# A hybrid retention and S5 encoder on eight cores: weight casts and VectorE side steps placed elsewhere

## The edit

Six things, all a matter of order and of which engine does the work; what is computed stays the same.

- Casts (`pool_norm`): that of `u` is issued behind the third tile of the first norm instead of ahead of the first; those of head 0 behind tiles 9, 11 and 13; those of heads 1 to 3 and of V behind the whole norm and the copies of `EB`.
- In the first sequence ScalarE evicts all V tiles; VectorE took the odd ones. The keys (`K` in `act_ret`) stay with ScalarE, both halves, as before.
- GpSimd clears `BD` as a whole at the start; VectorE cleared its halves in `dve_far`.
- `scan_ops` and `sum_ops` give side steps to the slots 1, 2, 3, where the gates are projected, and fewer to the slots from 10 on. Of the 41 steps of `dve_sums`, 7 instead of 10 slots of the last round hold one.
- The scan takes 2 steps per tile in the third norm instead of 1.5 on average, none with the last four transposes of the second sequence's `u` stage.
- The lag product and the taps stand one to three tiles later in the `u` stage of the first sequence (`FAR_U`, `FAR_M`).

```diff
+GATES = {1: 2, 2: 1, 3: 1}
 def scan_ops(s, hh, n):
     if s == 1:
         if hh == 0:
             return 1 if n >= 5 and n % 2 == 1 else 0
-        if hh == 1:
-            return 1 if n in SIDE and n < 18 else 0
-        if hh == 2:
-            return 1 if n in SIDE else 0
-        return (1 if hh == 3 else 2) if n >= 10 else 0
+        if hh < 4:
+            return GATES.get(n, 1 if n >= 16 else 0)
+        return GATES.get(n, 2 if n >= 10 else 0)
     if s == 2:
         if hh == 0:
-            return 1 if n >= 9 and n % 2 == 1 else 0
-        return 1 if hh == 1 and n >= 14 else 0
+            return 1 if n >= 7 and n % 2 == 1 else 0
+        return GATES.get(n, 1 if n in (16, 17) else 0) if hh == 1 else 0
 def sum_ops(hh, n):
     if hh == 0:
         return 1 if n >= 12 else 0
-    if hh == 3:
-        return 1 if n >= 14 else 0
-    return 1 if n >= (10 if hh == 4 else 11) else 0
+    return GATES.get(n, 1 if n >= (14, 14, 18, 17)[hh - 1] else 0)
-FAR_U = {7: 0, 8: 1, 9: 2, 10: 3, 12: 4, 13: 5, 15: 6}
-FAR_M = {5: 7}
+FAR_U = {9: 0, 10: 1, 11: 2, 12: 3, 13: 4, 15: 5}
+FAR_M = {4: 6, 6: 7}
...
             for key, v in cvals.items():
                 gpsimd.memset(cst[:, key:key + 1], float(v)).then_inc(*c_pool("cst", key))
-            convert_in(gpsimd, cv_u(0), UNIT_U, 2048, 512)
+            for i in range(2):
+                gpsimd.memset(BD[i], 0.0).then_inc(*c_pool("bd", i))
...
         def pool_norm(gpsimd, s):
             for i in range(0 if s == 0 else AHEAD, 16):
                 rstd(gpsimd, a_ss[s, i], g_rs(s, i), 0, i)
                 if s == 0:
-                    if 1 <= i < 13:
-                        h, part = divmod(i - 1, 3)
...
+                    if i == 2:
+                        convert_in(gpsimd, cv_u(0), UNIT_U, 2048, 512)
+                    if i in (9, 11, 13):
+                        convert_head(gpsimd, 0, (i - 9) // 2)
             if s == 0:
-                convert_in(gpsimd, cv_v(0), UNIT_V, 1536, 512)
                 gpsimd.wait_ge(*c_dve["pw"])
...
+                for h in range(1, 4):
+                    for part in range(3):
+                        convert_head(gpsimd, h, part)
+                convert_in(gpsimd, cv_v(0), UNIT_V, 1536, 512)
                 gpsimd.dma_start(out=wO, in_=w_out_d).then_inc(*cv_o(0))
...
-                if i >= 3 and i % 2 == 1:
+                if i >= 3 and (s == 0 or i % 2 == 1):
                     t = i - 3
                     scalar.wait_ge(*p_v[s, t])
                     scalar.activation(out=V[:, t, :], in_=pbf(2 + t % 2), func=AF.Copy).then_inc(*a_V(s, t))
...
+            vector.wait_ge(*c_pool["bd", 1])
-                    chained(vector, ops.memset(B[other, :, ds], 0.0))
...
         def dve_norm(vector, s):
             if s == 0:
-                for _ in range(5):
+                for _ in range(3):
                     next(small)
...
-                if 0 <= i - 2 < 16 and (i - 2) % 2 == 1:
+                if s > 0 and 0 <= i - 2 < 16 and (i - 2) % 2 == 1:
                     vector.wait_ge(*p_v[s, i - 2])
...
                 if s == 2 and 2 <= i < 16:
-                    scan_next(vector, 2 - i % 2)
+                    scan_next(vector, 2)
...
-                if s == 1:
-                    scan_next(vector, 1)
...
-                if s == 0 and t == 6:
+                if s == 0 and t == 8:
                     pe_lag(tensor)
```

More of the change, by code:

```diff
@@ L382, in emit @@
         st_tap, st_wide = [sig("st_tap%d" % i, 16) for i in range(2)], sig("st_wide", 16)
-        p_lag, st_lag, l_wvf = sig("p_lag"), sig("st_lag", 16), sig("l_wvf", 16)
+        st_lag, l_wvf = sig("st_lag", 16), sig("l_wvf", 16)
         l_nm, l_xt = sig("l_nm", 16), [sig("l_xt%d" % i, 16) for i in range(NX)]
@@ L766, in convert_in, with convert_head @@
             gpsimd.dma_start(out=wI_unit(off, ncols), in_=w_in_cols(c0, ncols)).then_inc(*done)
+        def convert_head(gpsimd, h, part):
+            if part == 0:
+                convert_in(gpsimd, cv_h[h](0), unit_g(h), 1024 + h * 128, 128)
+            elif part == 1:
+                convert_in(gpsimd, cv_h[h](1), unit_q(1, h), 512 + h * 128, 128)
+            else:
+                convert_in(gpsimd, cv_h[h](2), unit_q(0, h), h * 128, 128)
         def pool_norm(gpsimd, s):
@@ L1390, in dve_far @@
             yield
-            for d, H, other in ((0, H0, H1), (1, H1, H0)):
+            vector.wait_ge(*c_pool["bd", 1])
+            for d, H in ((0, H0), (1, H1)):
                 ds = slice(d * 16, d * 16 + 16)
                 for B, BB in zip(BD, (BBr, BBi)):
-                    chained(vector, ops.memset(B[other, :, ds], 0.0))
-                    chained(vector, ops.tensor_copy(out=B[H, :, ds], in_=BB[H, :, :]))
+                    chained(vector, ops.tensor_copy(out=B[H, :, ds], in_=BB[H, :, :]), *(("bd",) if d and B is BD[1] else ()))
                 yield
@@ L1426, in dve_far @@
                 if q == 0:
-                    vector.wait_ge(*p_lag[0])
+                    vector.wait_ge(*p_tap["lag"])
                     tt(lagst[0:16, :, :].rearrange("p g c -> p (g c)"), pbf(tap_bank(3))[0:16, :], diagD[0:16, :, :].rearrange("p g c -> p (g c)"), ALU.add, "lag0")
@@ L1786, in pe_lag @@
                 inst = tensor.matmul(out, lhsT=BBi[:, g, :], rhs=Cn_[:, g, :], start=False, stop=True)
-            inst.then_inc(*p_lag(0))
+            inst.then_inc(*p_tap("lag"))
         def pe_taps(tensor, q):
             tensor.wait_ge(*c_far["C", q, 1])
+            if q == 0:
+                tensor.wait_ge(*c_dve["bd"])
             for gp in range(2):
@@ L1839, in pe_norm @@
                     if t >= 2:
-                        tensor.wait_ge(*done_by(a_V, v_V, t)[s, t - 2])
+                        tensor.wait_ge(*norm_by(a_V, v_V, s, t - 2))
                     for kt in range(8):
@@ L1855, in transposes @@
                     tensor.wait_ge(*norm_by(a_UJ, v_UJ, s, 7))
-                    tensor.wait_ge(*a_V[s, 14])
-                    tensor.wait_ge(*v_V[s, 15])
+                    tensor.wait_ge(*norm_by(a_V, v_V, s, 14))
+                    tensor.wait_ge(*norm_by(a_V, v_V, s, 15))
                 if m == 4:
```

## The computation

```python
D_MODEL = 1024; SEQ = 2048; DEPTH = 1; RET_HEADS = 4; RET_HEAD_DIM = 128
SSM_GROUPS = 32; SSM_STATE = 64; D_FF = 2816            # 8 + 16 sequences

def _trunk(x, ...):
    h = _rms_norm(x, norm_mix)
    q, k, v, g, u = jnp.split(h @ w_in, [512, 1024, 1536, 2048], axis=-1)
    ret = _retention(q, k, v, g, ret_gn_gain)           # rotary, decay gamma^|n-m|, both directions
    ssm = _s5(u, lam_re, lam_im, log_dt, b_re, b_im, c_re, c_im, d_skip, glu_w, glu_b)
    x = x + jnp.concatenate([ret, ssm], axis=-1) @ w_out
    h = _rms_norm(x, norm_ffn)
    x = x + _conv_ffn(h, w_up, conv_w, conv_b, w_down)  # gelu(gate) * val after a width-3 conv
    return _rms_norm(x, norm_final)
# _s5: x_t = A x_(t-1) + B u_t for each group, forward and backward (associative scan),
#      y = C x + D u, then gelu and a sigmoid gate
```

## Baseline

| | us |
|---|---|
| time, median of 3 runs (2652.71 to 2831.47) | 2655.94 |
| the profiled execution's own time | 2648.06 |
| its span, core 2, the slowest (cores: 2636.4 to 2646.5) | 2646.5 |
| TensorE busy (90% of the span) | 2380.0 |
| VectorE busy (68%) | 1804.9 |
| ScalarE busy (48%) | 1270.0 |
| GpSimd busy (34%) | 896.4 |

### Profiler output for the unedited kernel

How to read it: one execution, slowest core, us unless ns; L and a number is a source line. 1 busy time by engine, 2 the same in 40 slices (tenths; PEclk the granted TensorE clock), 3 DMA queues, 4 the chain that set the end, 5 groups by cost and what they waited for, 6 DMA issues and landing times.

```text
span 2646.5 us, 39539 instructions; the slowest of 8 cores (2636.4 to 2646.5 us)
## 1 busy us (share of the span) xinstructions
PE 2380.0 (90%) x12744; PEld 1183.6 (45%) x12744; DVE 1804.9 (68%) x2371; ACT 1270.0 (48%) x1931; POOL 896.4 (34%) x962
## 2 busy tenths in 40 slices
PE   3798769876898699999999999999999999999998
PEld 1444336433554354444444544444444544444443
DVE  7667766777777545886797456976896356745752
ACT  4555554465446655551454355542552545533541
POOL 4207641476236521331232122331331113312330
PEclk9899979998999799999999999999999999999999
DMA  9822046686647384522423774414216765223212
GB/s 207 135 103 68 33 144 163 155 113 97 195 153 99 124 262 172 199 71 89 159 69 136 241 249 157 153 68 163 103 50 215 229 217 183 80 80 112 72 49 96
DMA packets 122375, 361.31 MB, mean 137 GB/s; under 512 B 22640, under 2 KB 52976, under 8 KB 107632
## 3 DMA queue, kind: packets, MB, share of 16 engines
q1 hardware_dynamic: 84336, 333.62, 37.5%
q0 software_dynamic: 37840, 25.17, 8.6%
HBM read 299.53 MB, written 112.71 MB: 156 GB/s over the span
## 4 chain that ended last, share of the span: by engine, by line
PE 74%; DVE 10%; issue 6%; ACT 5%; DMA 4%; POOL 1%; DVEq 0%; SPq 0%; ACTq 0%; POOLq 0%
PE ph L2152 31%; PE ph L2137 17%; PE ph L2102 6%; PE ph L1952 5%; PE ph L1873 3%; PE ph L1842 2%; PE ph L2085 1%; DVE big L1433 1%; DMA big<-x 1%; ACT big L1076 1%; DVE big L1598 1%; DMA big<-wU_s 1%; PE ph L1913 1%; DVE big L1626 1%; DVE big L1617 1%
## 5 line engine op out<-in xcount | busy, mean ns | idle before, releaser
L2152 PE MATMUL ph<-big 128*128 128x512 bf16 x4224 | 919.4, 381 | 15.9 <-DMA big<-wU_s 10.4
L2152 PEld LDWEIGHTS ph<-big 128*128 128x128 bf16 x4224 | 414.2, 98 | 520.0 <-issue 26.7
L2137 PE MATMUL ph<-big 128*128 128x512 bf16 x2112 | 457.0, 379 | 0.2 <-POOL big L884 0.2
L1749 DVE SCALAR_TENSOR_TENSOR big<-ph,big 128x1023 f32<-128x1023 f32 x264 | 338.1, 1281 | 143.2 <-ACT big L1196 85.3
L2137 PEld LDWEIGHTS ph<-big 128*128 128x128 bf16 x2112 | 206.6, 98 | 249.6 <-issue 0.9
L1952 PE MATMUL ph<-big 128*128 128x512 bf16 x1152 | 279.3, 389 | 20.7 <-DVE big L1598 18.3
L875 POOL TENSOR_TENSOR big<-big 128x1023 bf16<-128x1023 f32 x66 | 155.8, 2361 | 338.9 <-ACT big L1171 338.9
L795 POOL TENSOR_SCALAR big<-big 128x1 f32<-128x1 f32 x144 | 53.2, 370 | 624.3 <-ACT big L1178 376.3
L842 POOL TENSOR_TENSOR big<-big 128x512 bf16<-128x512 f32 x96 | 138.8, 1447 | 316.8 <-DVE big L1598 316.6
L1178 ACT ACTIVATE big<-big 128x1024 bf16<-128x1024 f32 x48 | 50.7, 1057 | 351.9 <-DVE big L1732 351.9
L1598 DVE TENSOR_TENSOR big<-ph,big 128x512 f32<-128x512 f32 x192 | 128.5, 683 | 81.8 <-ACT big L1057 66.4
(11 more groups left out here) (181 smaller groups left out, 3364.0 us busy)
## 6 DMA issues: line engine op xcount, KB each, us to landing
big<-wU_s SPq DMA_DIRECT2D x66, 1024.0 KB, 4.9
big<-x SPq DMA_DIRECT2D x96, 512.0 KB, 6.2
x_s<-big SPq DMA_DIRECT2D x48, 512.0 KB, 3.5
big<-x_s SPq DMA_DIRECT2D x48, 512.0 KB, 3.4
y<-big SPq DMA_DIRECT2D x48, 512.0 KB, 2.6
big<-wD_s SPq DMA_DIRECT2D x3, 5632.0 KB, 25.5
big<-s5far_s SPq DMA_DIRECT2D x6, 2048.0 KB, 10.9
big<-sx_s SPq DMA_DIRECT2D x6, 2048.0 KB, 9.9
```

The lines of the kernel that those rows point to most:

```text
L1749: vector.scalar_tensor_tensor(out=A_[:, vg, p + 1:p + 1 + n], in0=z[:, 0:n], scalar=cw[:, ch, 0:1], in1=A_[:, vg, p + 1:p + 1 + n], op0=AL ...
L2137: inst = tensor.matmul(pbf(down_bank(i) + hf), lhsT=lhsT, rhs=wdn[:, c, hf * 512:(hf + 1) * 512], start=c == 0, stop=c == NCT - 1)
L2152: inst = tensor.matmul(ph[u % 2 * 2 + vg][:, hf * 512:(hf + 1) * 512], lhsT=wup[n % NWU][:, kt, vg, (c % 2) * 128:(c % 2 + 1) * 128], rhs= ...
```

## Measured

Change in run time: +0.35%.

| | before | after |
|---|---|---|
| time, median, us (six runs each, 2647.95 to 2831.47 and 2659.64 to 2750.55) | 2651.3 | 2662.24 |
| ratio after / before | | 1.0035, 95% interval 1.0023 to 1.0048 |
| profiled execution's own time, us | 2648.06 | 2659.64 |
| its span on the slowest core, us | 2646.5 (core 2) | 2657.7 (core 7) |

A forecast was written before the change was run, and what follows sets the result against it. The prediction took DMA to feed the first norm, with ScalarE setting the pace after the change. It summed 2656 - 17 (norm) - 4 (tail) - 2 (gates' slots) = 2633 us, between 2612 and 2651.

The forecast's parts named there:

- S5 stage: The `u` stage behind the first norm, a chain of VectorE products that starts when the norm ends.
- Taking nine casts out of the norm frees 22 us of DMA time, of which 17 count.: First sequence's norm: moving 2.25 MB of head casts out frees about 22 us; ScalarE then sets the pace, so 17 count.
- The 37.6 us for which TensorE waited for tiles: First norm: TensorE's wait for the sixteen normalised tiles, cited for the claim that DMA feeds this stage.
- The S5 stage moves forward but does not get shorter.: First sequence, behind the norm: the chain of VectorE products starts earlier but keeps its length.
- its sentence on the slower side: Deferred casts hold back double-buffered stores: eight buffers 5 us late cost 40 us, 2673 us; slower by over 2%: 2%.
- a load that took 28.3 us beside the casts: A 256 KB load with the queues full, cited for the risk that deferred casts hold back stores.
- the price of the casts, 9.8 us of all sixteen engines per MB: First 110 us: the software queue, carrying weight casts, takes 66.9 us for 6.82 MB, 9.8 us per MB.
- Fewer products in the tail give 4 us, the gates' slots 2.: First sequence's tail: seven state-sum products instead of ten save 4 us; side steps in gates' slots save 2 over two sequences.
- The scan's extra steps in the third norm: Third norm: the scan's seven extra steps are short; no time was counted for them.
- The sum: Whole kernel: 2656 - 17 - 4 - 2 = 2633 us, 23 us gained.

## Review

### Why the prediction was wrong

The forecast was 2633 us, 0.9% faster; measured were 2662.24, 0.35% slower (1.0035, interval 1.0023 to 1.0048).

**The main cause** is that the deferred casts were not free where they went. Nine casts of head weights were put ahead of that of V and of the copies of two more matrices, which stood there before, and together they filled the queues from the end of the first norm to about 152 us (to about 124 before), right where the S5 stage stores its far products and taps through two staging buffers each. A 512 KB store, which lands in 3 us on free queues, landed after 33.4 us; ScalarE stood 22.9 us behind it, VectorE 16.1 us behind ScalarE, TensorE 15.5 us behind them. The stage took 98.8 us on the median core instead of 77.2 and gave back twice what the norm had gained. Issuing the same casts and copies at other times, in a kernel with the lag product at its old place, took the ratio from 1.0028 to 0.9933 (2636.02 us), and the heads started at 163.3 us instead of 186.6. Which of them would have had to move was not tried.

Point by point:

- *Taking nine casts out of the norm frees 22 us of DMA time, of which 17 count.* This step failed. The norm became 10.9 us shorter on the median core, but 10.5 of these lie before the first matmul of V, which started at 23.6 us instead of 34.1. That is the work of another move, which the forecast did not price: the cast of `u` was no longer issued beside the load of V's own weights, and that load took 13.9 us instead of 24.4. From the first to the last matmul of V it took 63.9 us, before the change 64.3, although the software queue's share of these 64 us fell from 72.3% to 25.5% (on the slowest cores). With the casts of the input weights put back where they were V started at 35.3 us and took 67.3; with the lag product back too, 34.2 and 64.0. So the nine casts were worth some 3 us at most. No run moved the cast of `u` alone. The 37.6 us for which TensorE waited for tiles do not show a stage short of DMA either: 19.0 of them are the start of the kernel, before there is a tile. What sets the pace of the 16 tiles was not isolated.
- *The S5 stage moves forward but does not get shorter.* This step failed too, and it cost the forecast its sign: the stage got longer, by 21.6 us. The forecast had the danger in its sentence on the slower side, with 40 us, and dismissed it because each buffer had two rounds of time. Two rounds are some 14 us (before the change VectorE came to the last product of the second, third and fourth set at 126.0, 133.0 and 139.7 us); the store needed 33.4. The forecast had read a load that took 28.3 us beside the casts, and that is the figure to hold against the 14. It also had the price of the casts, 9.8 us of all sixteen engines per MB, and never added up all that now stands behind the norm: by that figure the nine casts of heads, V and the two matrices, 6.03 MB, are some 59 us of full queues, beginning at 88 us. The first store is issued at 118.8.
- *The later place of the lag product was not priced.* VectorE makes its second set of products only after the lag has come back from TensorE. With the lag two tiles later VectorE waited 9.8 us for it. In the changed kernel that wait is hidden by the stalled stores: with the lag alone put back the time stayed (ratio 1.0028) and the stage took 99.4 us, 98.8 in the changed kernel. With the casts of the input weights alone put back the stage took 85.1 us and VectorE waited 15.3 us, 6.7 of them for a stop of TensorE within the lag product whose cause is not shown; the norm ended 15.1 us later than in the changed kernel, and the time stayed too (1.0032). With both put back the stage took 77.9 us, the ratio was 0.9984, and the heads started at 176.1 us, as before the change. So the later lag cost some 7 us with the queues full. With the deferred casts kept away from the stores it cost little: 78.6 us with the lag late, 76.2 with it early.
- *Fewer products in the tail give 4 us, the gates' slots 2.* The tail gave 4.9 us and the second sequence's `u` stage 4.0. The tail's ten products stood one to a slot, not two as the forecast has it, but three fewer make the same 5 us. The slots cost more than the tail gave. Slots 2 and 3 hold gates, but from slot 2 on they hold the retention state too, one step of VectorE per slot, and TensorE waited 9.0 us for those steps. The first heads took 155.1 us instead of 146.3. With the old slots for these products alone they took 146.2, the tail 52.2 (47.6 with the new slots), and the second heads started 4.2 us earlier. In the time itself that is not resolved (1.0009, interval 0.9982 to 1.0036). In the second sequence, where the scan steps moved in the same way, the heads took 141.3 us instead of 143.0. The scan's extra steps in the third norm were short, as forecast: V took 52.2 us there, 52.3 before.
- *The sum.* On the median core, to the start of the second heads: norm -10.9, `u` stage +21.6, heads +8.8, tail -4.9, second norm +1.4, second `u` stage -4.0, together +12.0 us, against -23 in the forecast.

That all these transfers share one set of engines is also what the Trainium skill says, in "DMA: Bandwidth & Descriptors", section "Issuing engines are not separate DMA queues": which engine starts a DMA changes nothing of where it runs, and transfers interleave. The traces agree: SyncE's stores and loads slowed down beside GpSimd's casts, 33.4 us against 3.0.

### What to carry to other kernels

Before a bulk transfer is moved off a stage, ask whether it paces that stage: here nine casts less left its tiles as slow as they were, and one cast less beside the load that everything waited for gave 10.5 us. A transfer that is moved needs a place, and the price of that place is read in two numbers: how long the queues will be full (here 10 us per MB cast), and how long the small transfers issued in that time may take before a double buffer runs dry. Putting it behind one stage only names the next victim; first the stores of the S5 stage, then, with the casts later still, the loads of the next heads' weights (31.6 us of waits). And when two causes stand side by side, undoing either alone may show nothing in the time (1.0028 and 1.0032 here, with both undone 0.9984): look at the stages, and take both away before either is acquitted.

### What the runs showed of the hardware

- Casts from DRAM to DRAM were dear: 6.03 MB (counted as written) took 55.2% of the sixteen engines over 110 us, 10.1 us per MB, while the plain transfers of the same stretch moved 7.71 MB in 21.8%, 3.1 us per MB. Packets under 512 B were 11,424 of 15,156 there, and all queues together moved 114 to 134 GB/s while they were full. The transfers with large rows came cheaper than those of head weights: 3.65 MB in 1134 packets took 27.5% of 110 us before the change, 8.3 us per MB; 2.33 MB of heads 1 to 3 in 9230 packets took 24.6% in the kernel with the casts apart, 11.6 us per MB.
- A store issued after a backlog of casts on another queue did not pass them: 512 KB needed 33.4 us against 3.0, and a tap store of 30 KB 31.8 us against a median of 1.9 us before. They landed at 152.2 and 152.7 us, the last transfer of the backlog at 152.3. Loads of 256 KB issued 0.6 to 1.5 us after the first of the ten casts, at 88.0 to 88.9 us, landed in 4.4 to 11.7 us.
- Beside such a backlog the issue itself took long: SyncE needed 18.24 us to issue a 30 KB store (median 0.3) in the changed kernel, and 27.32 us to issue a 256 KB load with the casts later still.
- On the slowest core TensorE stopped once, in or just behind the lag product, for which the profile shows no cause: 8.0 us before the change, 2.6 after, 6.7 with the casts of the input weights put back, 4.0 with the lag put back. The mean busy share of the DMA engines in those stretches was 0.67 to 1.24. In the two kernels where it was 0.01 and 0.19, no such stop was over 0.2 us. What links the two is not shown.
